# A residual norm's last steps moved ahead of the block's end, and operand splits spread over four units

## The chip, the cores and the metric

One Trainium2 chip, one of its cores. The metric is the device time of one execution in microseconds (us); lower is better. A change of this kernel's time under about 0.5% can't be told from none.

## The reference

A two-layer backbone on 512 latent and 256 context tokens (768 together) of width 1024, in f32. Layer 0 mixes tokens with a bidirectional RWKV-7 recurrence, layer 1 with grouped-query attention; a SwiGLU feed-forward network (FFN) follows each. Every sub-layer has a norm with modulation ahead of it and a gate behind it:

```
def rms_norm(x, g):
    y = xf * lax.rsqrt(jnp.mean(xf * xf, axis=-1, keepdims=True) + RMS_EPS)
    return (y * g)
# per sub-layer:  f = rms_norm(h, g) * (1 + scale) + shift ;  h = h + gate * sublayer(f)
lora_w = einsum('ebtr,erd->ebtd', tanh(einsum('btd,edr->ebtr', xw, w1)), w2)   # e: two directions, r: rank 64
lora_a = einsum('ebtr,erd->ebtd', einsum('btd,edr->ebtr', xa, a1), a2)
```

The change touches the norms whose input is the residual stream `h` (the FFN of layer 0, the attention and the FFN of layer 1) and the hidden rows of the two low-rank maps.

## The kernel before

**Layout.** `h` lies as eight tiles (`CT` = 8) of 128 channels by 768 tokens, channels on the partitions. Products are made in f32 from operands split into a rounded high part and the rest (`hi`, `lo`), three matmuls for one (`three_passes`, line 564). So each weight is loaded by SyncE, rounded by ScalarE (`round`, line 535, or line 2908), subtracted by VectorE or GpSimd (`subtract`, line 540, or 2962, 2979), and only then used by TensorE.

**Blocks.** The program is a row of blocks (`nc.Block()`), in each of which every engine has its own list of instructions; a block begins on all engines when all have ended the one before. Ahead of the change stand these: `rwkv_inputs` (projections and low-rank maps of the recurrence), the recurrence, `dense` (output projection, adds to `h`), `feed_forward_seven` (layer 0's FFN, adds to `h`), `qkv`, `attend`, `dense` (attention's projection, latent tokens only, adds to `h`), `feed_forward` (layer 1's FFN), `store`. Each loads its own weights with SyncE from its own start on; only the second `dense` has its first weights loaded by the block before.

**A residual norm** (class `Norm`) is shared out between the block that makes `h` and the block that reads it. The producing block squares tiles 0 to 5 as they are added (`square`, ScalarE, line 424) and sums them on GpSimd (`accumulate`, line 430) into `norm_squares`, and loads the root's table (`table`, 435). The reading block squares tiles 6 and 7 (`last_squares`, ScalarE, 440), has TensorE sum over the channels by matmuls of one column against ones (`sums`: the pool at line 447, the two squares at line 451, one bank to each block of 128 tokens), takes the root (`root`, ScalarE, 458), its reciprocal (`invert`, VectorE, 465), and turns the result back over all partitions with matmuls against the identity (`spread`, TensorE, 473). Then VectorE scales tile by tile (`scale`, 487), ScalarE adds the shift and rounds (`high`, 499), VectorE makes the low part (`low`, 506), and TensorE waits for that per tile (`ready`). ScalarE's list in the reading blocks puts the first roundings of weights between the root and `high`: four pieces in `feed_forward_seven`, two halves of `wv` in `qkv`, one weight ahead of and one behind the first `high` in `feed_forward`.

**Low-rank hidden rows.** `rwkv_inputs` runs 24 units, each one output tile of a projection. At unit 16 ScalarE copies the hidden rows out of the banks (`finish_low`, 885) and rounds them in four casts in a row (line 890); VectorE subtracts the four rests in a row at unit 17 (line 835); GpSimd waits for all four and then issues four DMAs that carry the rests to the other half of the partitions (line 704). All along SyncE loads weights (`proj_raw`, line 661) and blocks of the modulation map (`mod_raw`, line 170), which TensorE multiplies between the units' matmuls (line 187).

Of the kernel before, what the change touches and what calls it, by code (L numbers as in the profile page):

```python
# [399 lines left out]
class Norm:  # L400
# [20 lines left out]
    def square(self, act, m, s):  # L421

        act.wait_ge(self.pooled, 7 * self.number + 1 + m)
        act.activation(self.x[:, s:s + 1, self.at0:], self.h[:, bass.ds(m, 1), self.at0:], ACT.Square).then_inc(self.squared, 1)  # L424

    def accumulate(self, pool, m, s):

        pool.wait_ge(self.squared, self.tiles + 1 + m)
        pool.wait_ge(self.pooled, 7 * self.number + 1 + m)
# [24 lines left out]
    def root(self, act):  # L454
# [3 lines left out]
        act.activation(self.rows[:, 0:n], self.c.banks[:, 0:n, 0], ACT.Sqrt, scale=1.0 / D, bias=self.c.eps[:, 0:1])\  # L458
# [109 lines left out]
def rwkv_inputs(c, d, a, xx, hidden, low_rank, full, dram, mods_before):  # L568
# [6 lines left out]
    with ExitStack() as ctx:  # L575
# [77 lines left out]
        with nc.Block() as block:  # L653
# [96 lines left out]
            def _(dve):  # L750
# [59 lines left out]
                for n in range(UNITS):  # L810
# [20 lines left out]
                    if n == 2 * CT + 1:  # L831
                        for m in range(2):
                            for e in range(2):
                                dve.wait_ge(hidden_rounded, 2 * m + e + 1)
                                v.tensor_tensor(rest_of(m)[half(e)], hidden_of(m)[half(e)],
                                                stacked(low_rank, 2 * m + e)[half(e)].bitcast(F32), ALU.subtract)\
                                    .then_inc(c.maps_split, 1)
# [12 lines left out]
            def _(act):  # L850
# [27 lines left out]
                def finish_low(m):  # L878
# [7 lines left out]
                    if m == 1:  # L886
                        act.wait_ge(small_copied, 2 * len(PAD_PIECES))
                        for i in range(4):
                            rows = half(i % 2)
                            nc.scalar.copy(stacked(low_rank, i)[rows], hidden_of(i // 2)[rows]).then_inc(hidden_rounded, 1)  # L890
# [14 lines left out]
                for n in range(UNITS):  # L905
# [1272 lines left out]
def dense(c, name, weight, hi, lo, segs, h, layer, gate_row, norm, from_dram=None, raw=None):  # L2178
# [8 lines left out]
    with ExitStack() as ctx:  # L2187
# [8 lines left out]
        with nc.Block() as block:  # L2196
# [16 lines left out]
            def _(pe):  # L2213
# [14 lines left out]
                by_two(pe, 0, CT // 2, pair)  # L2228

            @block.scalar  # L2230
            def _(act):
# [11 lines left out]
                by_two(act, 0, CT // 2, pair)  # L2243
                norm.table(act)

            @block.gpsimd
            def _(pool):
                norm.clear(pool)
                with pool.Fori(1, CT // 2) as i:
                    for s in range(2):  # L2250
                        norm.accumulate(pool, 2 * i + s - 2, s)

            @block.vector
            def _(dve):
# [27 lines left out]
                add(CT - 1, 1)  # L2282


def feed_forward(c, d, h, hi, lo, layer, segs, norm, following=None):
# [12 lines left out]
    with ExitStack() as ctx:  # L2298
# [21 lines left out]
        with nc.Block() as block:  # L2320
# [17 lines left out]
            def _(pe):  # L2338
# [43 lines left out]
                norm.sums(pe)  # L2382
                norm.spread(pe)
# [3 lines left out]
            def _(act):  # L2387
# [26 lines left out]
                def outputs(half, j):  # L2414
                    for s in range(2):
# [3 lines left out]
                        elif half and following:  # L2419
                            act.wait_ge(added, ns * (CT + 2 * j + s - 1))  # L2420
                            following.square(act, 2 * j + s - 2, s)

                norm.last_squares(act)
                norm.root(act)
                halves(act, tile, outputs)
                if following:
                    following.table(act)

            @block.gpsimd
            def _(pool):  # L2430
                for s in range(2):
                    w.subtract(pool, s, s, CT)
                if following:
# [1131 lines left out]
```

## Time and profile before

| what | value |
|---|---|
| timed runs | 2172.87, 2173.28, 2180.13 us; median 2173.28 |
| the profiled execution | 2176.64 us |
| its span, first to last instruction | 2174.9 us |
| busy: TensorE matmul / weight load | 1996.0 us (92%) / 1746.3 us (80%) |
| busy: VectorE / ScalarE / GpSimd | 1223.3 (56%) / 837.6 (39%) / 373.2 (17%) us |
| mean granted TensorE clock | 0.963 of 2.4 GHz |

Times of instructions are in us from the span's start. PE is TensorE, PEld its weight loads, DVE VectorE, ACT ScalarE, POOL GpSimd, SPq SyncE's queue; a trailing q means the engine's instruction queue. A matmul of f32 operands that are not split is two instructions in the profile, so 12 sums of one column are six blocks of tokens.

### The profile page before, as it was taken

How to read it: one execution, taken by the hardware profiler on the slowest of the kernel's cores; microseconds unless marked ns; L12 is line 12 of the kernel's file. 1: busy time of each engine (PE TensorE's matmuls, PEld its weight loads, DVE VectorE, ACT ScalarE, POOL GpSimd, SP SyncE). 2: the span in 40 equal slices, each digit the busy share in tenths (PEclk: the TensorE clock that was granted, in tenths of full speed). 3: DMA queues.
4: the chain of work that ended last, by engine and by line, in shares of the span. 5: the costliest groups of instructions: out<-in, count | busy, mean ns of one | idle time of the engine just before them, and what ended most of it. 6: DMA issues, size and time to landing. Idle time of an engine off the chain costs nothing. (4 is left out here: it accounts for less than half of the span.)

```text
span 2174.9 us, 52682 instructions
## 1 busy us (share of the span) xinstructions
PE 1996.0 (92%) x22455; PEld 1746.3 (80%) x22455; DVE 1223.3 (56%) x1921; ACT 837.6 (39%) x1407; POOL 373.2 (17%) x391
## 2 busy tenths in 40 slices
PE   5799998699999988789999999998979898999998
PEld 3688887588888877789999999998645577888887
DVE  4865435677667763438756657574675434333333
ACT  2433334565565533234323233233325424422321
POOL 0000000666666652120000000012200010000000
PEclk8799998899999999889999999998989998999999
DMA  9677775101111000521222121112110023333332
GB/s 317 182 231 231 228 226 162 41 19 39 32 39 39 20 13 11 191 68 41 76 78 78 59 78 59 61 57 61 57 29 1 0 71 90 96 107 87 97 108 79
DMA packets 227129, 193.54 MB, mean 89 GB/s; under 512 B 13402, under 2 KB 211684, under 8 KB 226404
## 3 DMA queue, kind: packets, MB, share of 16 engines
q1 hardware_dynamic: 226596, 189.63, 28.1%
q8 instruction: 169, 2.77, 0.5%
q0 software_dynamic: 320, 0.79, 0.2%
q14 instruction: 44, 0.36, 0.0%
HBM read 171.77 MB, written 17.83 MB: 87 GB/s over the span
## 5 line engine op out<-in xcount | busy, mean ns | idle before, releaser
L540 DVE TENSOR_TENSOR ffn_lo<-ffn_raw,ffn_hi 128x1024 fp32r<-128x1024 f32 (+1 forms) x58 | 77.5, 1336 | 195.5 <-ACT ffn_hi L535 195.5
L564 PE MATMUL banks<-operand_hi,ffn_w_hi 128*128 128x384 f32 x464 | 156.1, 336 | 4.4 <-DVE operand_lo L506 4.4
L564 PE MATMUL banks<-operand_lo,ffn_w_hi 128*128 128x384 f32 x464 | 155.9, 336 | 0.0
L564 PE MATMUL banks<-operand_hi,ffn_w_lo 128*128 128x384 f32 x464 | 155.9, 336 | 0.0
L564 PE MATMUL banks<-mix_hi,proj_hi 128*128 128x386 f32 (+1 forms) x384 | 137.1, 357 | 14.9 <-DVE proj_lo L757 9.7
L564 PE MATMUL banks<-operand_hi,ffn_hi 128*128 128x512 f32 x352 | 138.2, 393 | 5.2 <-DVE operand_lo L506 2.8
L535 ACT CAST ffn_hi<-ffn_raw 128x1024 fp32r<-128x1024 f32 (+1 forms) x60 | 68.3, 1139 | 182.2 <-PE banks L564 182.1
L564 PE MATMUL banks<-operand_lo,ffn_hi 128*128 128x512 f32 x352 | 137.7, 391 | 0.0
L564 PE MATMUL banks<-operand_hi,ffn_lo 128*128 128x512 f32 x352 | 137.7, 391 | 0.0
L564 PE MATMUL banks<-mix_hi,proj_lo 128*128 128x386 f32 (+1 forms) x384 | 132.1, 344 | 0.0
L430 POOL TENSOR_TENSOR norm_squares<-norm_squares,norm_x 128x768 f32<-128x768 f32 (+1 forms) x18 | 29.8, 1656 | 587.7 <-ACT norm_x L424 587.7
L2141 POOL TENSOR_TENSOR lvl<-sc_b,level_mask 128x256 f32<-128x256 f32 x144 | 112.2, 796 | 41.9 <-DVE sc_b L1866 32.3
L2908 ACT CAST ffn_w_hi<-ffn_raw 128x512 fp32r<-128x512 f32 (+1 forms) x116 | 68.8, 605 | 130.9 <-PE banks L564 130.6
L564 PE MATMUL banks<-ffn_t_hi,ffn_w_hi 128*128 128x384 f32 x320 | 106.9, 334 | 0.0
L564 PE MATMUL banks<-ffn_t_lo,ffn_w_hi 128*128 128x384 f32 x320 | 106.9, 334 | 0.0
L564 PE MATMUL banks<-ffn_t_hi,ffn_w_lo 128*128 128x384 f32 x320 | 106.9, 334 | 0.0
L564 PE MATMUL banks<-mix_lo,proj_hi 128*128 128x386 f32 (+1 forms) x304 | 105.2, 346 | 0.0
L3075 DVE SCALAR_TENSOR_TENSOR residual_stream<-banks,mod,residual_stream 128x256 f32<-128x256 f32 x144 | 60.8, 477 | 73.4 <-PE banks L564 73.2
L564 PEld LDWEIGHTS banks<-mix_hi,proj_hi 128*128 128x128 f32 x384 | 74.2, 193 | 30.9 <-issue 15.7
L1645 PE MATMUL banks<-inverse_t,lvl 64*64 64x64 f32 x1920 | 81.0, 221 | 14.3 <-issue 5.9
L2979 DVE TENSOR_TENSOR ffn_w_lo<-ffn_raw,ffn_w_hi 128x512 fp32r<-128x512 f32 (+1 forms) x112 | 77.4, 692 | 27.4 <-ACT ffn_w_hi L2908 25.7
L564 PEld LDWEIGHTS banks<-operand_hi,ffn_w_hi 128*128 128x128 f32 x464 | 87.9, 189 | 4.7 <-DVE operand_lo L506 4.7
(325 smaller groups left out, 5686.9 us busy)
## 6 DMA issues: line engine op xcount, KB each, us to landing
mod_raw<-in_mod_w SPq DMA_DIRECT2D x96, 512.0 KB, 5.2
ffn_raw<-in_ff_w SPq DMA_DIRECT2D x32, 1024.0 KB, 5.3
ffn_raw<-in_ff_w SPq DMA_DIRECT2D x46, 512.0 KB, 3.8
ffn_raw<-in_ff_w SPq DMA_DIRECT2D x16, 704.0 KB, 4.6
proj_raw<-in_rw_wr SPq DMA_DIRECT2D x16, 256.0 KB, 5.3
proj_raw<-in_rw_wk SPq DMA_DIRECT2D x16, 256.0 KB, 6.0
proj_raw<-in_rw_wv SPq DMA_DIRECT2D x16, 256.0 KB, 5.6
rwkv_out_raw<-in_rw_wo SPq DMA_DIRECT2D x8, 512.0 KB, 4.2
```

Of the source, the lines that this page charges most:

```text
L430: pool.tensor_tensor(self.pool_sum[:, self.at0:], self.pool_sum[:, self.at0:], self.x[:, s, self.at0:], ALU.add)\
L535: signal(act, self.nc.scalar.copy(self.hi[s][:, 0:k_tiles, :], self.raw[s][:, 0:k_tiles, :]), self.rounded, self.at + n + 1)
L540: signal(eng, eng.tensor_tensor(self.lo[s][:, 0:k_tiles, :], self.raw[s][:, 0:k_tiles, :], self.hi[s][:, 0:k_tiles, :].bitcast(F32), ALU.s ...
L564: mm = pe.matmul(out, a, b, start=(first and n == 0), stop=(last and n == 2), skip_group_check=onto)
L1645: mm = pe.matmul(bank[half(h), q * CH:q * CH + CH], lvl[G.parity][n % 2][half(h), q, :], inv_t[G.parity][half(h), q, :], start=True, stop= ...
L2141: g.tensor_tensor(flat(lvl[G.parity][n % 2][:]).rearrange("p (a b x) -> p a b x", **blocks), lower_blocks(sc_b[G.third][:], n), flat(level ...
L2908: nc.scalar.copy(w_hi[x.n % SLOTS][:, 0:x.k_tiles, :], source(x)).then_inc(rounded, 1)
L2979: v.tensor_tensor(w_lo[x.n % SLOTS][:, k, :], source(x), w_hi[x.n % SLOTS][:, k, :].bitcast(F32), ALU.subtract)\
L3075: v.scalar_tensor_tensor(h[:, m, at:at + width], c.bank[bank_no(self, "down", part, m, q)][:, col:col + width], c.mod[:, 0, 40 + m, r:r + ...
```

## The change

In all three places the norm's end goes into the producing block. There tile 6 is also squared by ScalarE and added by GpSimd, only tile 7 is left as a last square (`last_square`), and `sums`, `root`, `invert` and `spread` follow it, all sums in columns of one bank. The blocks' ends and the loads stay where they are. In `rwkv_inputs` the four casts stand one at the end of each of units 16 to 19, the four subtractions one at the end of each of units 17 to 20.

```
-    def last_squares(self, act):
-        for b in range(2):
-            act.activation(self.x[:, b, self.at0:], self.h[:, CT - 2 + b, self.at0:], ACT.Square).then_inc(self.squared, 1)
+    def last_square(self, act):
+        act.activation(self.x[:, 2, self.at0:], self.h[:, CT - 1, self.at0:], ACT.Square).then_inc(self.squared, 1)
-    def sums(self, pe):
-        c = self.c
-        pe.wait_ge(self.pooled, 7 * (self.number + 1))
+    def sums(self, pe, bank):
+        pe.wait_ge(self.pooled, CT * (self.number + 1))
         for n, i in enumerate(self.blocks):
-            pe.matmul(c.bank[n][:, 0:1], self.pool_sum[:, i * P:(i + 1) * P], c.ones[:, 0:1], start=True, stop=False)
-        for b in range(2):
-            pe.wait_ge(self.squared, self.tiles + CT - 1 + b)
-            for n, i in enumerate(self.blocks):
-                mm = pe.matmul(c.bank[n][:, 0:1], self.x[:, b, i * P:(i + 1) * P], c.ones[:, 0:1], start=False, stop=(b == 1))
+            pe.matmul(bank[:, n:n + 1], self.pool_sum[:, i * P:(i + 1) * P], self.c.ones[:, 0:1], start=(n == 0), stop=False,
+                      skip_group_check=True)
+        pe.wait_ge(self.squared, self.tiles + CT)
+        for n, i in enumerate(self.blocks):
+            mm = pe.matmul(bank[:, n:n + 1], self.x[:, 2, i * P:(i + 1) * P], self.c.ones[:, 0:1], start=False, stop=True,
+                           skip_group_check=True)
         mm.then_inc(self.summed, 1)
...
# rwkv_inputs, VectorE
-                    if n == 2 * CT + 1:
-                        for m in range(2):
-                            for e in range(2):
-                                dve.wait_ge(hidden_rounded, 2 * m + e + 1)
...
+                    if 0 <= n - 2 * CT - 1 < 4:
+                        i = n - 2 * CT - 1
+                        dve.wait_ge(hidden_rounded, i + 1)
+                        v.tensor_tensor(rest_of(i // 2)[half(i % 2)], hidden_of(i // 2)[half(i % 2)],
+                                        stacked(low_rank, i)[half(i % 2)].bitcast(F32), ALU.subtract).then_inc(c.maps_split, 1)
# rwkv_inputs, ScalarE
-                    if m == 1:
-                        act.wait_ge(small_copied, 2 * len(PAD_PIECES))
-                        for i in range(4):
...
+                    if 0 <= n - 2 * CT < 4:
+                        act.wait_ge(small_copied, 2 * len(PAD_PIECES))
+                        rows = half(i % 2)
+                        nc.scalar.copy(stacked(low_rank, i)[rows], hidden_of(i // 2)[rows]).then_inc(hidden_rounded, 1)
# dense: TensorE, ScalarE, GpSimd, VectorE, each at the end of its list
+                norm.sums(pe, c.bank[6])
+                norm.spread(pe)
+                act.wait_ge(added, ns * (CT - 1))
+                norm.square(act, CT - 2, 0)
                 norm.table(act)
+                act.wait_ge(added, ns * CT)
+                norm.last_square(act)
+                norm.root(act, c.bank[6])
+                norm.accumulate(pool, CT - 2, 0)
+                norm.invert(dve)
# feed_forward: no longer there
-                norm.sums(pe)
-                norm.spread(pe)
-                norm.last_squares(act)
-                norm.root(act)
-                norm.invert(dve)
# feed_forward_seven: the same five lines go from its start; at its end
-                if following and m < CT - 2:
+                if m < CT - 1:
                     E.following(m)
+                pe.wait_ge(added, 3 * pe_part.of("added", PARTS - 1, CT - 2))
+                following.sums(pe, sum_bank(pe_part))
+                following.spread(pe)
+                following.table(act)
+                act.wait_ge(added, 3 * act_part.of("added", PARTS - 1, CT - 1))
+                following.last_square(act)
+                following.root(act, sum_bank(act_part))
+                for m in range(CT - 1):
+                    following.accumulate(pool, m, m % 2)
+                following.invert(dve)
# qkv: no longer there
-                norm.sums(pe)
-                norm.spread(pe)
-                norm.last_squares(act)
-                norm.root(act)
-                norm.invert(dve)
```

## Rows read from the trace of the kernel before

**Rows 1.** The norm's tile over the span: count, min/median/max ns of one, first and last.

```profile
L424 ACT ACTIVATE norm_x<-residual_stream x18: 632/846/849, 903.0 to 1782.0; 128x768 f32 x6, 128x768 f32<-128x768 f32 x6, 128x512 f32 x6
L430 POOL TENSOR_TENSOR norm_squares<-norm_squares,norm_x x18: 1285/1834/1850, 903.9 to 1782.8; 128x768 f32<-128x768 f32 x12, 128x512 f32<-128x512 f32 x6
...
L499 ACT ACTIVATE operand_hi<-norm_x,mod x40: 488/709/730, 967.1 to 1808.4; 128x512 fp32r<-128x512 f32 x24, 128x256 fp32r<-128x256 f32 x16
L506 DVE SCALAR_TENSOR_TENSOR operand_lo<-norm_x,mod,operand_hi x40: 475/743/2621, 969.8 to 1809.6; 128x512 fp32r<-128x512 f32 x24, 128x256 fp32r<-128x256 f32 x16
```

**Rows 2.** Timeline, first place: start, us, engine, line, operation, count [idle before].

```profile
955.20 1.27 DVE L2259 SCALAR_TENSOR_TENSOR residual_stream<-banks,mod,residual_stream 128x256 f32<-128x256 f32 x3 [7.13 <-PE banks L564]
...
956.95 12.69 SPq L2777 DMA_DIRECT2D ffn_raw<-in_ff_w  x3
957.00 1.47 PE L447 MATMUL banks<-ones,norm_squares 128*128 128x1 f32 x12 [1.90 <-PEq L2196]
958.33 4.74 PE L451 MATMUL banks<-ones,norm_x 128*128 128x1 f32 x24
963.60 2.18 ACT L2908 CAST ffn_w_hi<-ffn_raw 128x512 fp32r<-128x512 f32 x4 [0.23 <-DMA ffn_raw<-in_ff_w]
963.65 2.93 PE L473 MATMUL banks<-ident,norm_rows 128*128 128x128 f32 x12 [0.58 <-DVE norm_rows L465]
...
970.96 0.69 PE L564 MATMUL banks<-operand_hi,ffn_w_hi 128*128 128x384 f32 x1 [4.39 <-DVE operand_lo L506]
```

**Rows 3.** Timeline, second place: feed_forward_seven ends, qkv begins.

```profile
1481.12 1.27 DVE L3075 SCALAR_TENSOR_TENSOR residual_stream<-banks,mod,residual_stream 128x256 f32<-128x256 f32 x3 [2.90 <-PE banks L564]
1482.65 0.37 SPq L3134 DMA_DIRECT2D wv<-in_at_wv  x1
...
1489.37 1.99 ACT L3196 CAST wv_hi<-wv 128x1024 fp32r<-128x1024 f32 x2 [0.24 <-DMA wv<-in_at_wv]
...
1496.72 0.58 PE L564 MATMUL banks<-wv_hi,operand_hi 128*128 128x256 f32 x1 [4.39 <-DVE operand_lo L506]
```

**Rows 4.** Timeline, third place: the second dense ends, feed_forward begins.

```profile
1789.29 0.75 DVE L2259 SCALAR_TENSOR_TENSOR residual_stream<-banks,mod,residual_stream 128x512 f32<-128x512 f32 x1 [4.77 <-PE banks L564]
1790.53 29.03 SPq L530 DMA_DIRECT2D ffn_raw<-in_ff_w  x6
...
1794.91 1.03 ACT L535 CAST ffn_hi<-ffn_raw 128x1024 fp32r<-128x1024 f32 x1
...
1795.28 2.08 PE L473 MATMUL banks<-ident,norm_rows 128*128 128x128 f32 x8 [0.57 <-DVE norm_rows L465]
...
1800.04 2.37 POOL L540 TENSOR_TENSOR ffn_lo<-ffn_raw,ffn_hi 128x1024 fp32r<-128x1024 f32 x1 [1.67 <-ACT ffn_hi L535]
...
1802.46 0.80 PE L564 MATMUL banks<-operand_hi,ffn_hi 128*128 128x512 f32 x1 [0.64 <-POOL ffn_lo L540]
```

**Rows 5.** SyncE's waits over the span: total us, times, longest.

```profile
SPq L2196 <- PEq L2196: 51.9, 2, 32.0
...
SPq L2766 <- PEq L2766: 41.1, 1, 41.1
```

**Rows 6.** Stretches of the first place: us, engines' busy us, PEclk, DMA share, GB/s.

```profile
958.00:959.00 1.00, 1.00 (x11) 1.00 (x10) 0.00 (x0) 0.55 (x1) 0.00 (x0) 0.96 0.76 98
959.00:960.00 1.00, 1.00 (x7) 1.00 (x6) 0.00 (x0) 0.00 (x0) 0.00 (x0) 0.50 1.01 350
```

**Rows 7.** SyncE's loads at line 530, 1788 to 1800: issue to landing.

```profile
DMA to landing us min/median/max: 3.7/4.3/5.2
```

**Rows 8.** Timeline of rwkv_inputs, units 17 to 20.

```profile
286.42 3.91 DVE L835 TENSOR_TENSOR mix_lo<-low_rank_hidden,low_rank 64x768 fp32r<-64x768 f32 x4
...
290.33 11.74 SPq L170 DMA_DIRECT2D mod_raw<-in_mod_w  x4
...
300.56 1.08 PE L187 MATMUL banks<-mod_raw,cond 128*32 128x256 f32 x8 [2.74 <-DMA mod_raw<-in_mod_w]
...
329.17 8.47 SPq L170 DMA_DIRECT2D mod_raw<-in_mod_w  x4
```

More of the change, by code:

```diff
@@ L421, in square @@
     def square(self, act, m, s):
-        act.wait_ge(self.pooled, 7 * self.number + 1 + m)
+        act.wait_ge(self.pooled, CT * self.number + 1 + m)
         act.activation(self.x[:, s:s + 1, self.at0:], self.h[:, bass.ds(m, 1), self.at0:], ACT.Square).then_inc(self.squared, 1)
@@ L428, in accumulate @@
         pool.wait_ge(self.squared, self.tiles + 1 + m)
-        pool.wait_ge(self.pooled, 7 * self.number + 1 + m)
+        pool.wait_ge(self.pooled, CT * self.number + 1 + m)
         pool.tensor_tensor(self.pool_sum[:, self.at0:], self.pool_sum[:, self.at0:], self.x[:, s, self.at0:], ALU.add)\
@@ L2282, in _, with feed_forward @@
                 add(CT - 1, 1)
-def feed_forward(c, d, h, hi, lo, layer, segs, norm, following=None):
+                norm.invert(dve)
+def feed_forward(c, d, h, hi, lo, layer, segs, norm):
     nc = c.nc
@@ L2418, in outputs @@
                             finish(half, HT - 1, 0, s)
-                        elif half and following:
-                            act.wait_ge(added, ns * (CT + 2 * j + s - 1))
-                            following.square(act, 2 * j + s - 2, s)
-                norm.last_squares(act)
-                norm.root(act)
                 halves(act, tile, outputs)
-                if following:
-                    following.table(act)
             @block.gpsimd
@@ L2432, in _ @@
                     w.subtract(pool, s, s, CT)
-                if following:
-                    pool.wait_ge(norm.summed, norm.number + 1)
-                    following.clear(pool)
-                    with pool.Fori(1, CT // 2) as j:
-                        for s in range(2):
-                            following.accumulate(pool, 2 * j + s - 2, s)
             @block.vector
@@ L2654, in late @@
                 E.g_low(j)
-            E.begin()
             for n in range(SLOTS):
@@ L2755, in nothing @@
                 pass
-            begin = load = sum = round = low = normalize = plain_first = plain = silu = multiply = nothing
+            load = sum = round = low = normalize = plain_first = plain = silu = multiply = nothing
             combine_operand = split_operand = g_round = g_low = product = copy_first = second = third = quarter = down = add = following = nothing
@@ L2764, in bank_no, with sum_bank @@
             return E.use.at[("bank",) + key] % 8
+        def sum_bank(E):
+            return c.bank[bank_no(E, "down", PARTS - 1, CT - 2, 0)]
         with nc.Block() as block:
@@ L2894, in add @@
                             self.frees(("down", part, m, q), added, 3 * self.of("added", part, m))
-                schedule(Pe())
+                pe_part = Pe()
+                schedule(pe_part)
+                pe.wait_ge(added, 3 * pe_part.of("added", PARTS - 1, CT - 2))
+                following.sums(pe, sum_bank(pe_part))
+                following.spread(pe)
             @block.scalar
@@ L2908, in round @@
                         nc.scalar.copy(w_hi[x.n % SLOTS][:, 0:x.k_tiles, :], source(x)).then_inc(rounded, 1)
-                    def begin(self):
-                        norm.last_squares(act)
-                        norm.root(act)
                     def normalize(self):
@@ L2951, in following @@
                         following.square(act, m, m % 2)
-                schedule(Act())
-                if following:
-                    following.table(act)
+                act_part = Act()
+                schedule(act_part)
+                following.table(act)
+                act.wait_ge(added, 3 * act_part.of("added", PARTS - 1, CT - 1))
+                following.last_square(act)
+                following.root(act, sum_bank(act_part))
             @block.gpsimd
@@ L2962, in _ @@
                     nc.gpsimd.tensor_tensor(w_lo[n][:], source(x), w_hi[n][:].bitcast(F32), ALU.subtract).then_inc(rest, 1)
-                if following:
-                    pool.wait_ge(norm.summed, norm.number + 1)
-                    following.clear(pool)
-                    for m in range(CT - 2):
-                        following.accumulate(pool, m, m % 2)
+                following.clear(pool)
+                for m in range(CT - 1):
+                    following.accumulate(pool, m, m % 2)
             @block.vector
@@ L2995, in sum @@
                         v.tensor_tensor(sums[:, SUM[name]], a, b, op).then_inc(summed, 1)
-                    def begin(self):
-                        norm.invert(dve)
                     def normalize(self):
@@ L3144, in _ @@
             def _(pe):
-                norm.sums(pe)
-                norm.spread(pe)
                 for kt in range(CT):
@@ L3191, in _ @@
             def _(act):
-                norm.last_squares(act)
-                norm.root(act)
                 act.wait_ge(v_loaded, 16)
@@ L3267, in step @@
                                                             ALU.mult, ALU.mult), normed, n)
-                norm.invert(dve)
                 norm.scale(dve, 0)
```

9 lines of the change are left out of this document (2 added, 7 removed).

## The prediction, as put on record before the result

> **What bounds the kernel now.** I read the page first: TensorE is busy nearly throughout, so time is won or lost only where it pauses. The chain that ended last covers only the final store and tells nothing of the middle. So I went to the norm's tile, to see each instruction of a norm and its duration [rows 1], and then to the timeline around the three places where a producing block ends and the next begins with a norm: output projection to seven-product FFN [rows 2], that FFN to q/k/v [rows 3], attention projection to second FFN [rows 4].
>
> The reader should see the same order in each. TensorE's last product ends, VectorE adds the last tile, and only then does the next block begin on all engines: SyncE's first load of new weights and TensorE's first sum start within 0.05 us of each other, and the waits of SyncE say that it sat for 32.0, 41.1 and 19.9 us (51.9 less 32.0) until TensorE's queue reached the block's end [rows 5]. From there two things run side by side. The norm: two squares, three groups of sums, root, reciprocal, spread. The load: issue, landing, rounding by ScalarE, subtraction by GpSimd. In the first place the weights are cast at 963.60, after a wait for the DMA of only 0.23 us, and the spread of the norm starts at 963.65: the two branches were level. The second place is the same: a wait of 0.24 us, and a cast at 1489.37 for an issue at 1482.65 [rows 2, 3].
>
> **What the change does, part by part.** It moves the norm's end into the block before, in front of the block's end. It moves no DMA. So the loads, still the first thing of the next block, start only after the spread. That is what I cost; a block start before is called B, after B'.
>
> *Tile seven.* One more square (0.85 us for 768 columns, 0.63 for 512) and one more GpSimd addition (1.84, 1.29) [rows 1]. They hide behind the last tile's matmuls: VectorE idled 7.13, 2.90 and 4.77 us before the last add [rows 2 to 4], so tile seven was ready that much earlier; 0.85 + 1.84 fits, even in the tight second place, as the pool sums need not be done before the last square is. ScalarE's table load sits in the same gap. If that cover went, the 12 sums on the pool would start up to 0.5 us late. Cost 0.
>
> *The new tail, first place.* The last add ends at 955.20 + 1.27 = 956.47. Hop 0.05 and square 0.85: 957.37. Hop 0.05 and the 12 remaining sums, at the rate of the 12 sums that ran first before (1.47 us for 12): 958.89. Root, reciprocal and hops took 0.58 (sums end 958.33 + 4.74 = 963.07, spread starts 963.65): 959.47. Spread 2.93: 962.40. Block end 0.4 (956.47 to 956.95 was 0.48): B' = 962.8, against B = 956.95 [rows 2].
>
> The 2.93 is a price at half clock, and 1.47 one at full clock. The granted clock was 0.96 of 2.4 GHz in 958 to 959 and 0.50, the 1.2 GHz level, from 959 [rows 6]: it fell some 3.8 us after the last full matmul (which released the add at 955.20), through light sums. In the new order the sums fall ahead of that point and the spread behind it, so I keep both prices. Bounds: the spread at full clock, half of 2.93; the sums at the rate of the 24 that ran later before, 4.74 / 24 = 0.198 each, so +0.9.
>
> *What follows it.* Landing 6.65 after issue (956.95 to 963.60), four casts 2.18, all of which stand before the first normalized tile in ScalarE's order; then two shifts 0.49 + 0.71 and the low part of the second, 0.74 [rows 1, 2]. First matmul at B' + 10.8 = 973.6, against 970.96: **2.6 us later**. GpSimd's subtractions of the first two pieces end a microsecond earlier, so they do not bind. VectorE's scales, late before, now wait on nothing.
>
> *Second place.* Last add ends 1482.39; + 0.9 + 1.52 + 0.58 + 2.93 + 0.4: B' = 1488.7, B = 1482.65. Landing 6.72, two casts 1.99, shifts and low part 1.95: first matmul at 1499.4, against 1496.72 [rows 3]: **2.7 later**.
>
> *Third place.* Last add ends 1790.04. Square 0.63, 8 sums 0.98, 0.58, spread 2.08, hops and end 0.5: B' = 1794.8, B = 1790.53. TensorE needs two weights; the second bound it at 1802.46, when GpSimd's 2.37 us subtraction ended. After: landing 4.3 [rows 7], cast 1.03, hop, two subtractions 4.7: B' + 10.1, 1805.0 [rows 4]: **2.5 later**.
>
> The DMA page of the Trainium skill (DMA: Bandwidth & Descriptors, Rules for kernel authors) says to issue a DMA early, compute, and wait late. The change does the reverse at all three places: with the loads issued ahead of the tail, as the rule asks, the same move would end at the first rival's 2163.3, with them behind it at 2181.1; the landings of 6.65, 6.72 and 4.3 us, hidden in this trace, show what is uncovered.
>
> *Low-rank splits.* Four casts on ScalarE and four subtractions on VectorE (3.91 us together) [rows 8] are spread over units 16 to 20. TensorE has no wait there on the weights that stand behind them, so this saves nothing on its path; cover is the two-part weight buffer. But GpSimd's four crossing DMAs wait for all four subtractions, which ended at 290.33, and so move three units later: the four modulation loads that SyncE issued beside them at 290.33 have their like there at 329.17 [rows 8]. In before, a modulation load caught beside the crossings made TensorE wait 2.74 us [rows 8], with an estimated 0.9 more at the lower clock behind it (six matmuls at double their spacing). Later SyncE has as many modulation loads around them, so I take the stall as moved: 0, with bounds -3.6 (gone) and +3.6 (a second one).
>
> Sum: 2.6 + 2.7 + 2.5 + 0 = +7.8. The profiled execution took 2176.64 (span 2174.9 and 1.74 around it), 3.4 above the median 2173.28; so a profile near 2184.4 and a median of 2181.1, 0.36% slower. Its own range: spreads at full clock (-4.0) and landings 0.6 earlier each (-1.8), to sums at half clock (+2.4) and landings 0.9 later (+2.7): 2175.3 to 2186.2. About 0.5%, 10.9 us, is what a measurement of this kernel can tell from no change.
>
> **Rivals.** *The loads do not bind* (faster). If weights landed in time, the first matmul would follow the spread's end as before: by 4.4 at the first two places (966.58 to 970.96), 5.1 at the third (1797.36 to 1802.46). From the new B' that gives 967.2, 1493.1 and 1799.9: -3.8, -3.6, -2.6, so 2163.3. It decides from a landing of 4.0, 4.0 and 1.8 us behind B' instead of 6.65, 6.72 and 4.3. For it: all of the norm's tail really leaves the new block. Against it: SyncE's waits. With the crossing stall gone too, 2159.7, over 0.5%.
>
> *The clock stays up* through the tail: three spreads at full clock, -4.0, so 2177.1. For it: the spread now comes 4.3, 4.3 and 3.0 us behind the start of the last add, where it came 8.5 behind it in the first place. Against it: there the clock had fallen after 3.8. The Trainium skill (TensorE: Matmul & The Clock Gate, What's actually happening) says that the moment of the change moves from run to run, which makes this rival possible in one place and not in another.
>
> *A second crossing stall* (slower). The crossings meet the modulation loads of 329.17 and the stall before 300.56 remains too: +3.6, so 2184.7, 0.53% slower. It decides from 3.1 us of added wait. For it: four modulation loads are issued in that stretch as well [rows 8]. Against it: the crossings leave the earlier place when they arrive at the later one.
>
> **How the numbers follow.** My forecast 0.62; loads not binding 0.08; clock up 0.15; second stall 0.15. The range must reach from the clock rival with early landings and no crossing stall (2177.1 - 1.8 - 3.6 = 2171.7) some way into the loads rival, 2168, and up to the stall rival with half-clock sums and late landings (2184.7 + 2.4 + 2.7), 2189; that leaves out some 0.15. Faster by over 0.5% only if loads and crossing both turn out well: 0.04. Slower: over half of the stall rival and the upper end of the forecast, 0.21. Within: 0.75.
>
> **What would show it.** In the profile after: root, reciprocal and spread (TensorE 128x128 matmuls on the norm's rows) before the first load of the next block, which is issued 6.3, 6.3 and 4.8 us behind the last add; the first cast of new weights with a DMA wait of several us instead of 0.23; scales starting at once with the block; the first matmuls 10.8 and 10.7 us behind the block's start, the third place's second weight 10.1. Wrong, if SyncE's loads are issued before the spread, if the spread takes under 2 us, or if the wait on a modulation load appears in a place beside the old one.

## The result, and the profile of the changed kernel

| | before | after |
|---|---|---|
| all runs beside each other, median (lowest to highest), us | 2176.31 (2172.87 to 2180.13), 6 runs | 2187.47 (2184.54 to 2192.83), 6 runs |
| ratio, 95% interval | | 1.0055 [1.0043, 1.0067] |
| the profiled execution, its span, us | 2176.64, 2174.9 | 2184.54, 2182.7 |

The change makes the kernel 0.55% slower, 11 to 12 us. The forecast of +7.8 us had the sign, and its range held the time. The likeliest class (within 0.5%) is missed by a little, and the interval lies on both sides of that edge. The measured 2187.47 also lies above the forecast's own range, which ended at 2186.2; that is because before's median, over six runs, is 2176.31 and no longer the 2173.28 that the forecast started from.

In what follows, the first place is the edge from the output projection to layer 0's FFN, the second that from this FFN to q/k/v, the third that from the attention's projection to layer 1's FFN. The profiled execution of after is the fastest of its six, so its span (+7.8) understates the loss by some 3 us. It holds -4.4 in `rwkv_inputs`, +0.5 from there to the first place, and +2.7, +4.1 and +4.9 in the stretches from each place's last add to the next one's or to the end.

The first place, in the timeline of after (start, us, engine, line, operation, count [idle before]); it answers to [rows 2] (three dots stand for rows left out):

```profile
951.31 1.27 DVE L2263 SCALAR_TENSOR_TENSOR residual_stream<-banks,mod,residual_stream 128x256 f32<-128x256 f32 x3 [7.12 <-PE banks L563]
...
953.51 1.67 PE L449 MATMUL banks<-ones,norm_x 128*128 128x1 f32 x12 [1.07 <-ACT norm_x L439]
...
955.83 2.93 PE L472 MATMUL banks<-ident,norm_rows 128*128 128x128 f32 x12 [0.65 <-DVE norm_rows L464]
959.04 12.04 SPq L2768 DMA_DIRECT2D ffn_raw<-in_ff_w  x3
959.09 3.24 DVE L486 SCALAR_TENSOR_TENSOR norm_x<-residual_stream,gain,banks 128x256 f32<-128x256 f32 x6 [3.31 <-PEq L2192]
964.39 2.18 ACT L2901 CAST ffn_w_hi<-ffn_raw 128x512 fp32r<-128x512 f32 x4 [8.91 <-DMA ffn_raw<-in_ff_w]
965.08 5.59 POOL L2954 TENSOR_TENSOR ffn_w_lo<-ffn_raw,ffn_w_hi 128x512 fp32r<-128x512 f32 x4 [18.10 <-ACT ffn_w_hi L2901]
...
967.01 2.52 DVE L505 SCALAR_TENSOR_TENSOR operand_lo<-norm_x,mod,operand_hi 128x256 fp32r<-128x256 f32 x2 [4.69 <-ACT operand_hi L498]
...
969.59 0.69 PE L563 MATMUL banks<-operand_hi,ffn_w_hi 128*128 128x384 f32 x1 [10.83 <-DVE operand_lo L505]
```

Sums, root and spread now stand ahead of the first load, which is issued 6.46 us behind the last add (952.58; forecast 6.3). VectorE scales at once, and the first cast waits 8.91 us for the DMA where it waited 0.23 in [rows 2]. The first matmul comes 17.01 us behind the last add instead of 14.49. The same in the second place, answering to [rows 3]; the last add ended at 1481.23:

```profile
1484.25 2.93 PE L472 MATMUL banks<-ident,norm_rows 128*128 128x128 f32 x12 [0.58 <-DVE norm_rows L464]
1487.45 0.37 SPq L3122 DMA_DIRECT2D wv<-in_at_wv  x1
...
1493.12 1.99 ACT L3180 CAST wv_hi<-wv 128x1024 fp32r<-128x1024 f32 x2 [9.15 <-DMA wv<-in_at_wv]
...
1494.24 4.83 POOL L3214 TENSOR_TENSOR wv_lo<-wv,wv_hi 128x1024 fp32r<-128x1024 f32 x2 [14.37 <-ACT wv_hi L3180]
...
1495.55 4.07 DVE L505 SCALAR_TENSOR_TENSOR operand_lo<-norm_x,mod,operand_hi 128x256 fp32r<-128x256 f32 x2 [4.82 <-ACT operand_hi L498]
1499.68 0.58 PE L563 MATMUL banks<-wv_hi,operand_hi 128*128 128x256 f32 x1 [12.50 <-DVE operand_lo L505]
```

And in the third, answering to [rows 4]; the last add ended at 1792.99:

```profile
1797.99 11.22 SPq L529 DMA_DIRECT2D ffn_raw<-in_ff_w  x4
...
1802.55 1.04 ACT L534 CAST ffn_hi<-ffn_raw 128x1024 fp32r<-128x1024 f32 x1 [7.26 <-DMA ffn_raw<-in_ff_w]
...
1803.67 5.12 POOL L539 TENSOR_TENSOR ffn_lo<-ffn_raw,ffn_hi 128x1024 fp32r<-128x1024 f32 x2 [14.18 <-ACT ffn_hi L534]
...
1804.38 2.19 DVE L505 SCALAR_TENSOR_TENSOR operand_lo<-norm_x,mod,operand_hi 128x512 fp32r<-128x512 f32 x1 [4.31 <-ACT operand_hi L498]
...
1806.68 0.75 DVE L486 SCALAR_TENSOR_TENSOR norm_x<-residual_stream,gain,banks 128x512 f32<-128x512 f32 x1
1807.35 2.00 DVE L505 SCALAR_TENSOR_TENSOR operand_lo<-norm_x,mod,operand_hi 128x512 fp32r<-128x512 f32 x1
...
1808.85 0.79 PE L563 MATMUL banks<-operand_hi,ffn_hi 128*128 128x512 f32 x1 [0.58 <-POOL ffn_lo L539]
```

The reader is to see two things that the forecast had not. Landings are shorter than before's at the first two places (5.35 and 5.67 us against 6.65 and 6.72, from issue to the cast). And VectorE's low parts are longer: 2.52 for a pair of pieces, 4.07 for a pair, 2.19 for one. In [rows 1] the median of one is 0.74, and in the kernel before the pair at the first place took 1.14. One low part in the third place was long there too:

```profile
969.77 1.14 DVE L506 SCALAR_TENSOR_TENSOR operand_lo<-norm_x,mod,operand_hi 128x256 fp32r<-128x256 f32 x2
...
1800.89 2.06 DVE L506 SCALAR_TENSOR_TENSOR operand_lo<-norm_x,mod,operand_hi 128x512 fp32r<-128x512 f32 x1
```

Each long one overlaps a GpSimd subtraction, and ends 0.3 to 0.6 us behind the end of one: GpSimd's two halves in the second place, 4.83 us together, end at 1499.07, the low parts at 1499.62. The scale at 1806.68, also beside GpSimd, keeps its 0.75; it reads one operand from the banks, the low part reads both tiles from SBUF. The slowing goes both ways: in the third place GpSimd's second subtraction, begun beside a low part, took 2.70 us and not 2.35, and that one is what TensorE's second weight waits for. The row at 1800.89, beside the subtraction at 1800.04 in [rows 4], and the maximum of 2621 ns in [rows 1], a low part of `qkv` beside another subtraction, were this, seen before and not read.

The Trainium skill (SBUF — State Buffer, SBUF: two separate sides) says that VectorE with two SBUF inputs and GpSimd reading SBUF share ports by an exclusive lock, and that the later one blocks until the other's instruction ends. The ends of the low parts, 0.3 to 0.6 us behind those of GpSimd's instructions, agree with that.

In `rwkv_inputs` GpSimd's crossings have moved, as forecast; answering to [rows 8], in the timeline:

```profile
320.53 2.23 POOL L703 DMA_DIRECT2D low_rank<-mix_lo  x4 [320.08 <-DVE mix_lo L833]
```

and TensorE's waits between 280 and 358 (us in all, times, longest) have an entry that the first profile of before has as 3.6, 2, 2.7:

```profile
PE banks L187 <- DMA mod_raw<-in_mod_w: 2.5, 3, 1.4
```

### The profile page after: what moved, and what is told of

Same layout as the page of the kernel before. It is cut to its first block and busy times, and to the rows that moved or that the text cites. A ratio compares the mean times of both kernels' runs of the same rounds, so it can differ in the third digit from the quotient of the medians.

```text
span 2182.7 us, 52631 instructions
## 1 busy us (share of the span) xinstructions
PE 1986.9 (91%) x22423; PEld 1738.4 (80%) x22423; DVE 1230.2 (56%) x1921; ACT 837.5 (38%) x1407; POOL 379.8 (17%) x394
## 5 line engine op out<-in xcount | busy, mean ns | idle before, releaser
L563 PE MATMUL banks<-operand_hi,ffn_hi 128*128 128x512 f32 x352 | 138.8, 394 | 11.2 <-DVE operand_lo L505 8.9
L430 POOL TENSOR_TENSOR norm_squares<-norm_squares,norm_x 128x768 f32<-128x768 f32 (+1 forms) x21 | 34.8, 1658 | 592.6 <-ACT norm_x L424 592.6
```

Of the source, the lines that this page charges most:

```text
L430: pool.tensor_tensor(self.pool_sum[:, self.at0:], self.pool_sum[:, self.at0:], self.x[:, s, self.at0:], ALU.add)\
L563: mm = pe.matmul(out, a, b, start=(first and n == 0), stop=(last and n == 2), skip_group_check=onto)
```

## Experiments

For all kernels: microseconds from the end of the last add to the first matmul of the next block (first and second place) and to TensorE's second weight (third place; where that no longer waits, the first matmul), and the time as a ratio to before, run beside it on the same chip. In after's profile the three lengths are 17.01, 18.45 and 15.86, in the first profile of before 14.49, 14.33 and 12.42.

| kernel | place 1 | place 2 | place 3 | median, us (before beside it) | ratio, 95% |
|---|---|---|---|---|---|
| before, second profile | 14.83 | 14.68 | 12.71 | 2172.87 (2173.42) | 0.9998 [0.9988, 1.0009] |
| splits alone | 15.12 | 14.99 | 12.88 | 2181.65 (2177.32) | 1.0023 [1.0011, 1.0035] |
| splits alone, again | 15.13 | 15.01 | 12.90 | 2180.83 (2176.95) | 1.0013 [0.9999, 1.0026] |
| norm alone | 17.34 | 18.72 | 15.73 | 2187.20 (2177.32) | 1.0048 [1.0035, 1.0061] |
| change again | 16.37 | 18.94 | 15.03 | 2184.60 (2173.42) | 1.0052 [1.0037, 1.0068] |
| VectorE subtracts | 17.13 | 17.43 | 14.94 | 2192.57 (2177.32) | 1.0075 [1.0061, 1.0088] |
| loads ahead | 12.74 | 13.79 | 11.39 | 2176.74 (2177.32) | 1.0002 [0.9992, 1.0013] |
| halfway | 13.16 | 13.52 | 11.01 | 2172.62 (2173.42) | 0.9993 [0.9983, 1.0003] |
| split ahead | 10.55 | 11.73 | 7.24 | 2165.24 (2173.42) | 0.9956 [0.9942, 0.9971] |
| split ahead, halfway | 11.58 | 11.82 | 7.89 | 2171.60 (2176.95) | 0.9976 [0.9963, 0.9990] |
| split ahead, splits in one unit | 10.68 | 10.62 | 7.58 | 2165.67 (2176.95) | 0.9953 [0.9937, 0.9969] |
| split ahead, crossings apart | 11.29 | 11.20 | 7.07 | 2161.27 (2171.42) | 0.9943 [0.9929, 0.9957] |

**Splits alone.** Before, with the two hunks of `rwkv_inputs` and nothing else.

```
+                    if 0 <= n - 2 * CT - 1 < 4:
+                        i = n - 2 * CT - 1
+                        dve.wait_ge(hidden_rounded, i + 1)
...
+                    if 0 <= n - 2 * CT < 4:
```

> Only the low-rank splits are spread over units; the norms stay as before. Theory (the norm's tail uncovers the loads; splits cost nothing): the time of before, ratio 0.999 to 1.001; the mod_raw stall of 2.74 us at 300.56 goes and one of about 1.4 us appears at some 330. Rival (the splits carry the part of the 12 us that the three places do not explain, places 11.5 of 12.0 in one profile): the splits make it 2 us or more slower, ratio above 1.001. Other rival (rwkv_inputs ended 4.3 us earlier in the one profile of the change because of the splits): ratio 0.998 or less.

Measured 1.0023: the first rival, not the theory. It was repeated below, with a smaller ratio.

**Norm alone.** The change without those two hunks.

> Only the norm's part is changed; the splits stay in one unit. Theory: all of the loss is here, 10 to 12.5 us over before (ratio 1.0046 to 1.0058), with loads issued 6.3 to 6.5 and 5 us behind the last add and first matmuls 17.0 and 18.5 us behind it. Rival that the splits give 4.3 us back: then this kernel alone is 14 to 16.5 us slower (1.0065 or more).

Measured +9.9 us, a ratio of 1.0048, as the theory had it. The norm's part is the loss or nearly all of it, and the 4.4 us by which `rwkv_inputs` ended earlier in after's profile (353.5 against 357.9) are not a gain of the splits: this kernel, without them, ended it at 352.9.

**Loads ahead.** The raw buffers are allocated around both blocks, and SyncE issues the first loads at the end of its list in the producing block: two weights in each `dense` (`ahead`), `wv` in `feed_forward_seven`.

```
+                if ahead:
+                    ahead(sp, w)
...
+                sp.wait_ge(rest, last_piece[len(items) - 2] + 1)
+                sp.dma_start(raw[WV_RAW][:].rearrange("p (k e) -> p k e", k=CT), d["at_wv"][0].rearrange("(k p) e -> p k e", p=P))\
+                    .then_inc(v_loaded, 16)
```

> The whole change, and the first loads of the reading block (two of ffn_raw, wv, two of ffn_raw) are issued by SyncE in the producing block, so that they have landed when it ends. Loads theory with VectorE's low part slowed by GpSimd (2.5, 4.1, 2.2 us as in the change): first matmuls 5.9, 7.3 us behind the block's start and the second weight 6.1 behind it in the third place; some 14 us faster than the change, 2 us faster than before (2174, ratio 0.999). Loads theory without contention (the rival on record, first matmul 4.4 us behind the spread): 10 us faster than before, 2166. Rival (the loads are not what is late, the tail itself or the clock is): within 4 us of the change, 2183 or more.

At the three places this wins 4.3, 4.7 and 4.5 us against after's profile, 13.4 in all where 14 were expected: that is more than the 10.1 that after's profile lost at them, so the late loads are the loss. The low parts stay long, as the contention theory had it; the time, 2176.74, is 3 us above the expected 2174 and far from the rival's 2166.

```profile
968.16 2.18 ACT L2907 CAST ffn_w_hi<-ffn_raw 128x512 fp32r<-128x512 f32 x4 [3.57 <-PEq L2192]
...
968.86 5.14 POOL L2960 TENSOR_TENSOR ffn_w_lo<-ffn_raw,ffn_w_hi 128x512 fp32r<-128x512 f32 x4 [12.60 <-ACT ffn_w_hi L2907]
...
971.35 3.20 DVE L505 SCALAR_TENSOR_TENSOR operand_lo<-norm_x,mod,operand_hi 128x256 fp32r<-128x256 f32 x2
...
974.60 0.69 PE L563 MATMUL banks<-operand_hi,ffn_w_hi 128*128 128x384 f32 x1 [6.74 <-DVE operand_lo L505]
```

The cast starts with the block, with no wait on a DMA; what the matmul waits for is the 3.20 us low part beside GpSimd.

**VectorE subtracts.** The change, but in the three reading blocks VectorE and not GpSimd subtracts the first rounded weights (shown for `feed_forward_seven`).

```
-                    nc.gpsimd.tensor_tensor(w_lo[n][:], source(x), w_hi[n][:].bitcast(F32), ALU.subtract).then_inc(rest, 1)
...
+                            v.tensor_tensor(w_lo[n][:], source(x), w_hi[n][:].bitcast(F32), ALU.subtract).then_inc(rest, 1)
```

> The whole change, but the first subtractions of new weights in the three reading blocks (four ffn pieces, two halves of wv, two ffn weights) are done by VectorE instead of GpSimd; the loads stay late. Contention theory (GpSimd's subtraction slows VectorE's low part of tile 0 to 2.5, 4.1, 2.2 us): the low parts fall back to 0.74 to 1.2 us, first matmul 1.1 and 2.0 us and the third place's second weight 2.1 us earlier than in the change, in all some 5 us: 2182, ratio 1.0032 to before. Rival (the low part is slow for another reason, such as ScalarE's writes or the late operands): low parts stay at 2 us and more, and VectorE's added subtractions (0.7, 1.2, 1.2 us each) leave the time at that of the change or above, 2187 to 2190.

The rows show the cause, and the time does not reward the cure: 2182 was expected. First place:

```profile
972.89 2.50 DVE L2984 TENSOR_TENSOR ffn_w_lo<-ffn_raw,ffn_w_hi 128x512 fp32r<-128x512 f32 x4 [3.70 <-ACT ffn_w_hi L2896]
...
975.31 1.13 DVE L486 SCALAR_TENSOR_TENSOR norm_x<-residual_stream,gain,banks 128x256 f32<-128x256 f32 x2
...
976.36 1.14 DVE L505 SCALAR_TENSOR_TENSOR operand_lo<-norm_x,mod,operand_hi 128x256 fp32r<-128x256 f32 x2
...
977.56 0.69 PE L563 MATMUL banks<-operand_hi,ffn_w_hi 128*128 128x384 f32 x1 [10.87 <-DVE operand_lo L505]
```

With GpSimd idle the pair of low parts takes 1.14 again (1.14 and 0.75 at the other places), at all three. But VectorE's own 2.50 us of subtractions, and a scale behind them, stand in front of it: 17.13 us behind the add, no better than 17.01. There the wait only changed its owner; the other two places gain 1.0 and 0.9 us on after's. The time, 5.4 us above norm alone's, was not expected and is not explained by the places: in the profiles, from the first place's last add to the end, this kernel is 1.0 us shorter than norm alone. It also holds the spread splits, which norm alone does not, and its `rwkv_inputs` ends some 3 us later. Whether that is the reason is not shown: change again holds them too and lost little more than norm alone.

**Halfway.** The change, but last square, sums, root, inverse and spread back at the head of the reading block (shown for `dense` and `feed_forward`).

```
-                norm.sums(pe, c.bank[6])
-                norm.spread(pe)
...
-                norm.last_square(act)
-                norm.root(act, c.bank[6])
...
-                norm.invert(dve)
...
+                norm.sums(pe, c.bank[6])
+                norm.spread(pe)
                 halves(pe, tile, outputs)
...
+                norm.last_square(act)
+                norm.root(act, c.bank[6])
                 halves(act, tile, outputs)
```

> The change's tile 7 on GpSimd and its sums in one bank stay, but the last square, sums, root, inverse and spread go back to the start of the reading block, beside the loads. Theory (what costs is the tail ahead of the loads, not the norm's new form): first cast 0.2 to 0.6 us behind the spread's end again, first matmuls 11.2 to 13 us behind the last add at the first place (before 14.5, change 17.0), 11.4 to 13.5 at the second (14.3, 18.5), second weight 10.9 at the third (12.4, 15.9): 4 to 8 us faster than before, ratio 0.9964 to 0.9982. Rival (the new form of the sums, or the seventh tile's wait for GpSimd, has a cost of its own): same as before or slower, 1.000 or more.

At the places it does what was expected or nearly: 13.16, 13.52 and 11.01. Against the mean of the four profiles with before's norm and weights that is 1.7, 1.2 and 1.7 us less, so at the places the norm's new form is a gain by itself, and its new position ahead of the loads costs. The time does not show it: 0.9993, with 1 inside the interval, where 4 to 8 us were expected. The splits, which it holds, may take part of the gain; that is not shown.

**Split ahead.** Loads ahead, and the first weights also rounded and subtracted in the producing block: by ScalarE ahead of the last square, by VectorE in its gap between the last two adds (`wv`: behind the adds of the two tiles before the last).

```
+                    def round(self, act):
+                        act.wait_ge(loaded[0], 16)
+                        for n in range(SLOTS):
+                            nc.scalar.copy(w_hi[n][:], self.source(n)).then_inc(rounded, 1)
...
                 add(CT - 2, 0)
+                if ahead:
+                    ahead.subtract(dve)
                 add(CT - 1, 1)
```

> The whole change, and the reading blocks' first weights are not only loaded but also rounded (ScalarE) and subtracted (VectorE) in the producing block, in the gaps ahead of the last adds; GpSimd's subtractions are gone. Loads-and-contention theory, with VectorE's 2.3 us per tile (scale and low part) as the next bound: low parts of tile 0 at 1.14 us for two pieces (0.75 in the third place), first matmuls about 9.6, 9.6 and 7.5 us behind the last add, but the first tile's end only 2 to 2.6 us earlier than with the loads alone ahead; about 11 us faster than before, ratio 0.995. If the first matmul sets the end, not VectorE: 14.5 us, 0.9933. Rival (a shared cost that neither loads nor splits explain): not below the run with the loads alone ahead, 0.999 to 1.000.

Measured 0.9956, 8.2 us by the medians where 11 were expected: faster than both kernels. The first matmuls come at 10.55, 11.73 and 7.24 us where 9.6, 9.6 and 7.5 were expected. Low parts 1.14 and 0.75, and nothing behind the spread but the norm itself:

```profile
958.83 2.78 PE L472 MATMUL banks<-ident,norm_rows 128*128 128x128 f32 x12 [0.65 <-DVE norm_rows L464]
...
961.94 3.24 DVE L486 SCALAR_TENSOR_TENSOR norm_x<-residual_stream,gain,banks 128x256 f32<-128x256 f32 x6 [3.16 <-PEq L2194]
...
965.09 1.14 DVE L505 SCALAR_TENSOR_TENSOR operand_lo<-norm_x,mod,operand_hi 128x256 fp32r<-128x256 f32 x2
...
966.29 0.69 PE L563 MATMUL banks<-operand_hi,ffn_w_hi 128*128 128x384 f32 x1 [4.68 <-DVE operand_lo L505]
```

**Change again.** The change unaltered, on another chip.

> The change once more, unaltered, beside the others on one chip. Theory: 10 to 12.5 us over before, as the change without the splits (2187.2); the splits add 0. Rival (the splits cost 4 to 5 us also beside the new norm, as they did alone): 2191 to 2192, ratio 1.0065 or more.

Measured 1.0052: the theory's 10 to 12.5 us. The low parts are those of after, 2.52, 4.07 and 2.18. The rival, 4 to 5 us more for the splits beside the new norm, is not borne out; its 1.0065 lies at the interval's upper edge.

**Before again.** The kernel before unaltered.

> The kernel before, unaltered, for a profile beside the others on this chip and as a measure of what no change looks like: ratio 1.000 (0.999 to 1.001), the recurrence's length between 513 and 520 us as in the six profiles so far. Rival (the recurrence is really longer in each kernel that differs from before): it stays at 513 to 515 here.

Ratio 0.9998, with an interval of 0.1% to either side: in such a comparison less than the 0.5% named ahead can be told from no change. Up to the first place's last add (954.57) it differs from the first profile by 1.9 us with nothing changed; over all kernels that point lies between 949.9 and 961.9, so lengths are compared place by place. Part of that is the recurrence, which no edit touches: from its first matmul to that of `dense` it lasted 523.4 us in the first profile, 526.0 here and 522.7 to 530.2 over all kernels. One more profile does not settle whether it is longer in kernels that differ from before. The step behind the third place wanders too: from the second weight to the next tile 13.61 us in the first profile of before and 14.92 in this one, as TensorE stayed at half clock until 5.8 us behind its second weight and not 3.0. In after it was 6.0, and 15.01 to the next tile, which is why that stretch lost 4.9 us and the third place only 3.4.

**Splits again.** As splits alone.

> The low-rank splits alone, once more, as in the first run of them (1.0023, 2181.65 against 2177.32). Theory (they cost nothing, and the recurrence behind them, which no edit touches, is what differs from run to run): ratio 0.9993 to 1.0012. Rival (the splits cost 4 to 5 us): 1.0018 to 1.0025 again.

Measured 1.0013, between the two.

**Split ahead, halfway.** Split ahead with the edit of halfway.

> As the run with the weights split ahead, but the last square, sums, root, inverse and spread stand at the start of the reading block instead of the end of the producing one. Theory (the tail is the same chain on either side of the block's edge, and only what can run beside it counts; with the weights ready nothing is left beside it): first matmuls within 1.5 us of that run's (10.6, 11.7, 7.2 us behind the last add), the time within 3 us of it, ratio 0.995 to 0.9965. Rival (the move itself pays, once the loads do not bind): 4 us or more slower than that run, ratio 0.9975 or above.

First matmuls within 1.0 us of split ahead's, as the theory; the time is 0.9976, the rival's edge, with an interval that overlaps split ahead's. At the places, against the mean of the three split-ahead kernels with the tail moved, moving it is worth 0.7, 0.6 and 0.6, 2 us in all: there the pool's sums hide behind the last add. Of the 13 us that those three kernels gain at the places on the four profiles with before's norm and weights, this 2 is the position's, 4.7 the norm's new form (halfway) and 6.4, about half, the weights'.

**Split ahead, splits in one unit.** Split ahead with `rwkv_inputs` as before.

> As the run with the weights split ahead, but the low-rank splits in one unit as before. Theory (splits cost nothing): ratio 0.995 to 0.9965, as with them. Rival (they cost 4 to 5 us): 0.9935 or less.

0.9953, as the theory; the rival's 0.9935 lies only just outside the interval.

**Crossings apart.** Split ahead, and

```
-                pool.wait_ge(c.maps_split, 4)
                 for m in range(2):
                     for e in range(2):
+                        pool.wait_ge(c.maps_split, 2 * m + e + 1)
```

> As the run with the weights split ahead, but GpSimd issues each crossing DMA right after its own subtraction, one in each of units 17 to 20, instead of four together after the last. Stall theory (the four crossings together, now issued at 320 to 322 beside modulation loads, make TensorE wait in three places for 2.3 to 3.1 us in all in 280 to 358, in nine of nine kernels with spread splits, against 0.5, 0.8, 1.7 and 3.6 in four with one unit): the waits for mod_raw there fall to 1 us or less, one crossing beside each group of loads; 1 to 2 us faster than the run with the weights split ahead, ratio 0.9945 to 0.9955. Rival (the waits come of something else that the spreading moved): 2.3 to 3.1 us of wait stay, ratio as that run's.

TensorE's waits for mod_raw between 280 and 358:

```profile
PE banks L187 <- DMA mod_raw<-in_mod_w: 0.7, 2, 0.4
```

GpSimd's issues in the timeline:

```profile
286.29 0.70 POOL L703 DMA_DIRECT2D low_rank<-mix_lo  x1 [285.84 <-DVE mix_lo L833]
295.68 0.52 POOL L703 DMA_DIRECT2D low_rank<-mix_lo  x1 [8.69 <-DVE mix_lo L833]
308.27 0.51 POOL L703 DMA_DIRECT2D low_rank<-mix_lo  x1 [12.08 <-DVE mix_lo L833]
322.01 0.51 POOL L703 DMA_DIRECT2D low_rank<-mix_lo  x1 [13.22 <-DVE mix_lo L833]
```

2.6 us of wait fell to 0.7: four crossings together are what stalls TensorE. The time fell to 0.9943, the lowest of all, but that is within split ahead's interval and shows nothing by itself. The modulation loads' landings tell the same. Of those issued between 314 and 335, in after and then here:

```profile
DMA to landing us min/median/max: 3.5/5.0/9.2
```

```profile
DMA to landing us min/median/max: 3.5/5.0/5.8
```

Over all profiles the slowest landing there took 9.0 to 9.9 us in the nine with four crossings beside it, and 5.3 to 6.2 in the other five. Of the loads issued between 284 and 300, where one unit has its crossings, the slowest took 6.6 to 9.8 with one unit and 5.2 to 6.2 without. So the slow landing moves with the crossings, as the prediction had it; what differs is how often TensorE waits for it. With one unit it does not in every execution: before's second profile shows

```profile
PE banks L187 <- DMA mod_raw<-in_mod_w: 0.8, 2, 0.4
```

where its first has 3.6 with the 2.74 of [rows 8] in it. Over all profiles: 3.6, 0.8, 1.7 and 0.5 us with one unit, 2.3 to 3.1 in all nine with the splits spread and four crossings together, and `rwkv_inputs` ends at 354.1 (351.8 to 357.9) and at 356.3 (353.5 to 357.6) in the mean, 2.2 us apart, which is less than the range within either group; in this kernel at 352.7.

## Why the prediction was right, and where it was not

- **The tail ahead of the loads: right.** B' came 6.46, 6.22 and 5.00 us behind the last add (forecast 6.3, 6.3, 4.8), the spread took 2.93 again, and the first casts waited for DMAs. Loads ahead shows that this is the cause: 13.4 us at the places. So the rule of the Trainium skill (DMA: Bandwidth & Descriptors, Rules for kernel authors) that the prediction cites holds here: with the loads issued ahead of the tail, those 13.4 us came back.
- **The first rival, loads that do not bind: refuted** for the change, by its waits. Its price is too good as well: with the loads ahead the places gain 1.8, 0.5 and 1.0 on [rows 2 to 4], not 3.8, 3.6 and 2.6, since the low parts, beside GpSimd, then bind. With the subtractions moved as well (split ahead) the places gain 3.9, 2.6 and 5.2, more than the rival's 10.0 in all.
- **What follows the tail: three terms mis-sized.** "Landing 6.65" and 6.72 measured 5.35 and 5.67, so the forecast had 1.3 and 1.05 too much; why they are shorter was not tested. "Two shifts 0.49 + 0.71 and the low part of the second, 0.74" was added up as if VectorE were alone: the low parts took 1.4, 2.9 and 1.4 us more, since the moved loads also move GpSimd's subtractions onto them. In the third place the low part is not what the second weight waits for; there the "two subtractions 4.7" took 5.12, and block start and landing were 0.2 us late each. So the terms 2.6, 2.7 and 2.5 became 2.5, 4.1 and 3.4 in the two profiles, and 2.0, 4.0 and 2.8 between the means of three profiles with the change's norm and weights and four with before's: 8.8. That the first place came out at 2.5 is luck, as the short landing and the long low part cancel there. That GpSimd's subtractions "do not bind" was true of their results at the first two places, not of what they block. VectorE subtracts and split ahead show it by taking GpSimd away.
- **The low-rank splits, "stall as moved: 0": wrong.** The crossings and the slow landings moved as forecast, but the 2.74 us of TensorE's wait that before's profile shows were one draw; three other profiles with one unit had 0.5 to 1.7 in the stretch. Spread over four units, TensorE waits 2.3 to 3.1 us in all nine profiles. Crossings apart shows the mechanism. What it costs in time is not shown: the ends of `rwkv_inputs` give +2.2, not clear of their spread and within the bound of +3.6; the third rival had the direction, not the size.
- **The clock rival: refuted** as a saving of 4.0. The spreads took 2.93, 2.93 and 2.07 in after, and 2.64, 2.93 and 1.72 in change again, so that it came true in two places there by 0.6 us in all. In after the granted clock (the value before the last two, as a share of 2.4 GHz) fell ahead of the spread, answering to [rows 6]:

```profile
953.00:954.00 1.00, 0.49 (x5) 0.50 (x5) 0.00 (x0) 0.45 (x1) 0.00 (x0) 1.00 0.00 0
954.00:955.00 1.00, 1.00 (x9) 1.00 (x9) 0.00 (x0) 0.00 (x0) 0.00 (x0) 0.84 0.00 0
955.00:956.00 1.00, 0.35 (x2) 0.26 (x3) 0.19 (x1) 0.27 (x1) 0.00 (x0) 0.50 0.00 0
```

The change lost 11.2 us by the medians of both its measurements. The places account for 8.8. The same profiles, taken over the whole stretches from each last add to the next or to the end, give 2.3, 4.5 and 3.1, 9.9 in all, which is also what norm alone lost. The 1.3 us left over would be the splits', and is not clear of noise. What stays open is the size of the splits' cost (1.0013 to 1.0023 alone, nothing measurable beside the new norm) and why VectorE subtracts timed 5 us worse than its places.

## What to carry to other kernels

Work moved in front of a block's edge delays everything that the next block starts with, its DMAs first: hoist the loads together with the work, or ahead of it. When a stage slides in time, list what it now overlaps on VectorE and GpSimd, not only what it waits for. Read a stall from several executions before counting it as removed or moved.

## What the runs showed of the hardware

- A VectorE instruction with both inputs in SBUF beside a GpSimd subtraction ended 0.3 to 0.6 us behind GpSimd's instruction: 0.75 us became 1.4 (halfway) to 2.2 (after) in the third place, a pair of 1.14 became 2.3 (halfway) to 4.1 (after). One with an operand in the banks kept its 0.75. GpSimd's next subtraction, begun while such a one ran, took 2.70 us in place of 2.35 (third place of after).
- Twelve one-column sums took 1.5 to 2.7 us over all kernels, depending on where the clock fell to half: 1.50 in the second place of after, with the granted clock at full up to 1483 and 0.88 in the microsecond behind, 2.62 in that of split ahead, with 0.50 from 1478.
- Four 64-partition DMAs issued together by GpSimd stretched the slowest of SyncE's concurrent landings from 5.8 (crossings apart) to 9.2 us (after).
- The first weight at the first place landed 6.0 to 6.7 us behind its issue in the five profiles where sums and squares ran beside it, and 5.2 to 5.3 in the four where they had ended before. The cause was not tested.
